# First sums of weight blocks: an accumulating transfer onto a second load in place of VectorE

**Profiler page.** The page is one execution under the profiler, slowest core; times in us unless marked ns, Lnnn a source line. Parts: engine busy times, 40 slices in busy tenths (PEclk is TensorE's granted clock), DMA queues, the critical chain, the costliest instruction groups (busy, mean ns, idle before and its releaser), DMA issues.

```text
span 2383.7 us, 30664 instructions
## 1 busy us (share of the span) xinstructions
PE 2365.5 (99%) x12503; PEld 2035.0 (85%) x12503; DVE 1710.3 (72%) x2383; ACT 1185.8 (50%) x1649; POOL 25.7 (1%) x60
## 2 busy tenths in 40 slices
PE   9999999999999999999999999999999999999998
PEld 8988888888888888888899888888888888888886
DVE  6776566678867867867787765666788678678686
ACT  4545444455545445445455454444554454454453
POOL 2000000000000000000000000000000000000001
PEclk9999999999999999999999999999999999999999
DMA  9554554746655655665645555556466656656553
GB/s 329 197 195 159 177 172 164 245 144 219 218 184 177 216 183 184 212 192 188 226 166 200 176 166 187 161 193 211 149 225 212 192 191 198 194 192 196 190 191 114
DMA packets 201372, 458.01 MB, mean 192 GB/s; under 512 B 7488, under 2 KB 12912, under 8 KB 200080
## 3 DMA queue, kind: packets, MB, share of 16 engines
q1 hardware_dynamic: 199616, 444.91, 56.6%
q0 software_dynamic: 1616, 11.14, 1.2%
HBM read 452.35 MB, written 3.67 MB: 191 GB/s over the span
## 4 chain that ended last, share of the span: by engine, by line
PE 96%; DVE 2%; ACT 1%; issue 0%; DMA 0%; SPq 0%; DVEq 0%; ACTq 0%
PE pw L612 33%; PE pw L615 16%; PE pw L669 7%; PE pw L668 7%; PE pw L667 7%; PE pw L627 6%; PE pw L629 6%; PE pw L628 6%; PE pa L860 1%; PE pa L667 1%; PE pa L669 1%; PE pa L668 1%; DVE w_lo L1296 1%; ACT w_hi L1020 1%; PE pa L741 0%; PE pa L774 0%
## 5 line engine op out<-in xcount | busy, mean ns | idle before, releaser
L1296 DVE TENSOR_TENSOR w_lo<-raw,w_hi 128x1024 fp32r<-128x1024 f32 (+1 forms) x804 | 956.4, 1204 | 449.7 <-ACT w_hi L1020 440.7
L1020 ACT ACTIVATE w_hi<-raw 128x1024 fp32r<-128x1024 f32 (+1 forms) x804 | 827.0, 1042 | 805.2 <-PE pw L615 416.7
L612 PE MATMUL pw<-act_a,w_hi 128*128 128x512 f32 (+1 forms) x3456 | 1064.8, 389 | 0.9 <-DVE ikw L1527 0.7
L615 PEld LDWEIGHTS pw<-act_a,w_lo 128*128 128x128 f32 x3456 | 645.7, 188 | 130.6
L615 PE MATMUL pw<-act_a,w_lo 128*128 128x256 f32 (+1 forms) x3456 | 671.0, 275 | 0.0
L612 PEld LDWEIGHTS pw<-act_a,w_hi 128*128 128x128 f32 x3456 | 527.2, 189 | 2.8 <-DVE ikw L1527 1.5
L667 PE MATMUL pw<-w_hi,act_b 128*128 128x512 f32 x728 | 283.3, 389 | 0.0
L668 PE MATMUL pw<-w_lo,act_b 128*128 128x512 f32 x728 | 283.2, 389 | 0.0
L669 PE MATMUL pw<-w_hi,act_b 128*128 128x512 f32 x728 | 283.2, 389 | 0.0
L1028 ACT ACTIVATE half<-pw 128x256 f32<-128x256 f32 (+1 forms) x216 | 81.3, 376 | 170.7 <-PE pw L615 170.7
L669 PEld LDWEIGHTS pw<-w_hi,act_b 128*128 128x128 f32 x728 | 136.6, 188 | 28.3
(11 more groups left out here) (239 smaller groups left out, 2047.3 us busy)
## 6 DMA issues: line engine op xcount, KB each, us to landing
raw<-in_w_up_dram SPq DMA_DIRECT2D x128, 1024.0 KB, 5.3
raw<-in_w_down_dram SPq DMA_DIRECT2D x128, 1024.0 KB, 5.6
raw<-in_w_in_dram SPq DMA_DIRECT2D x124, 1024.0 KB, 5.1
raw<-in_w_out_dram SPq DMA_DIRECT2D x32, 1024.0 KB, 5.0
work<-in_ln_g_dram POOLq DMA_DIRECT2D x4, 1024.0 KB, 5.7
work<-in_ln_b_dram POOLq DMA_DIRECT2D x4, 1024.0 KB, 9.3
raw<-in_w_in_dram SPq DMA_DIRECT2D x7, 512.0 KB, 9.2
out_dram<-y SPq DMA_DIRECT2D x8, 256.0 KB, 2.3
```

Of the source, the lines that this page charges most:

```text
L612: nc.tensor.matmul(both, hi[:, i, cols], act_a[:, k, :, FROM[c]:SEQ], start=(k == 0), stop=False)
L615: last = nc.tensor.matmul(pw[:, b, n_tok:2 * n_tok], lo[:, i, cols], act_a[:, k, 0, FROM[c]:SEQ], start=False, stop=(k == KT - 1))
L1020: nc.scalar.activation(unit_hi(c, u)[:, i:, :], raw_unit(c, u)[:, i:, :], ACT.Copy) \
L1296: V.tensor_tensor(unit_lo(c, u)[:, i:, :], raw_unit(c, u)[:, i:, :], unit_hi(c, u)[:, i:, :].bitcast(F32), ALU.subtract).then_inc(lo_ready, 1)
```

**Timings so far.**

- median of 3 runs: 2385.3 us (2385.29 to 2385.57)
- profiled execution: 2385.41 us, span 2383.7 us
- TensorE busy: 2365.5 us (99%), granted clock 0.998
- VectorE busy: 1710.3 us (72%)
- ScalarE busy: 1185.8 us (50%)
- GpSimd busy: 25.7 us (1%)
- moved by DMA: 458.01 MB, mean 192 GB/s
- chain that ended last: TensorE 96%, VectorE 2%, ScalarE 1%

**Computes.**

```python
for l in range(DEPTH):
    m = hybrid_mixer(x, ...)
    x = layer_norm(ALPHA * x + m, ln1_g[l], ln1_b[l])
    hdn = jnp.square(jax.nn.relu(x @ w_up[l]))              # (256, 8192)
    x = layer_norm(ALPHA * x + hdn @ w_down[l], ln2_g[l], ln2_b[l])
```

**Patch.** The two first sums of a slot are no longer made by VectorE. SyncE loads one pair of blocks a second time into a buffer, and GpSimd's queue adds the other pair onto it with an accumulating transfer. The two slots of a chunk have a buffer each: `v_r` and `half`. Since the transfer adds, the signs of the forms and of what is added to y change with it. VectorE still makes the second sums.

```diff
-        sums_13 = v_r[:]
+        sums_13 = [v_r[:], half[:].rearrange("p h t -> p (h t)").rearrange("p (i n) -> p i n", n=COLS)]
...
+            def load_sums(c, i, src, n0):
+                if i == 0:
+                    sp.wait_ge(forms_ready, QUARTERS * (c // NC) + (c % NC - MLP0) // Q_CHUNKS + 1)
+                    if PAIRS_BEFORE[c] > 0:
+                        d = max(d for d in range(c) if FIRST[d])
+                        sp.wait_ge(lo_ready, slot_end(d, SEVEN_SLOTS[d][0]))
+                else:
+                    sp.wait_ge(lo_ready, BASE[c] + PAIR + 1)
+                k = pair_row(c, SEVEN_SLOTS[c][i])
+                nc.sync.dma_start(sums_13[i], src[:, k:k + PAIR_STEP + 1:PAIR_STEP, (n0 + 1) * COLS:(n0 + 2) * COLS]) \
+                    .then_inc(sums_landed[i], 16)
...
+                            if FIRST[c] and s == 0:
+                                load_sums(c, 0, w[layer, quarter], n0)
                             load(c, s, w[layer, quarter, :, rows, cols])
+                            if SECOND[c] and s == 0:
+                                load_sums(c - 1, 1, w[layer, quarter], n0)
...
+            def add_sums(c, i):
+                quarter, j = divmod(c % NC - MLP0, Q_CHUNKS)
+                k, n0 = pair_row(c, SEVEN_SLOTS[c][i]), j - UPS
+                pool.wait_ge(sums_landed[i], 16 * (PAIRS_BEFORE[c] + 1))
+                nc.gpsimd.dma_start(sums_13[i].rearrange("p i n -> p (i n)"),
+                                    down_v[c // NC, quarter, :, k, n0 * COLS:(n0 + 2) * COLS], accum_op=ALU.add) \
+                    .then_inc(sums_added[i], 16)
...
                 load_ln(layer, ln2_g, ln2_b)
+                for c in range(layer * NC, (layer + 1) * NC):
+                    if FIRST[c]:
+                        add_sums(c, 0)
+                        add_sums(c, 1)
...
-                if s in SEVEN_SLOTS[c] and part in (1, 2):
-                    act.wait_ge(sums_ready, 2 * sevens_before(c, s) + part)
+                if s in SEVEN_SLOTS[c] and part == 1:
+                    act.wait_ge(sums_added[SEVEN_SLOTS[c].index(s)], 16 * (PAIRS_BEFORE[c] + 1))
+                if s in SEVEN_SLOTS[c] and part == 2:
+                    act.wait_ge(sums_ready, sevens_before(c, s) + 1)
...
-                V.tensor_tensor(sums_13, raw[:, at + 1:at + 4:2, :], raw[:, at:at + 2, :], ALU.subtract).then_inc(sums_ready, 1)
-                dve.wait_ge(sums_ready, n + 1)
-                did(V.tensor_tensor(sums_24[:, 0, :], raw[:, at + 3, :], sums_13[:, 0, :], ALU.subtract))
-                steps.wait()
-                V.tensor_tensor(sums_24[:, 1, :], raw[:, at + 2, :], sums_24[:, 0, :], ALU.subtract).then_inc(sums_ready, 1)
+                i = SEVEN_SLOTS[c].index(s)
+                if i > 0:
+                    dve.wait_ge(lo_ready, slot_end(c, SEVEN_SLOTS[c][0]) - 1)
+                dve.wait_ge(sums_added[i], 16 * (PAIRS_BEFORE[c] + 1))
+                did(V.tensor_tensor(sums_24[:, 0, :], raw[:, at + 3, :], sums_13[i][:, 0, :], ALU.add))
+                steps.wait()
+                V.tensor_tensor(sums_24[:, 1, :], raw[:, at + 2, :], sums_24[:, 0, :], ALU.add).then_inc(sums_ready, 1)
...
-                    did(V.tensor_tensor(forms[:, 1], forms[:, 0], early[:, :, 0:P], ALU.subtract))
+                    did(V.scalar_tensor_tensor(out=forms[:, 1], in0=forms[:, 0], scalar=-1.0, in1=early[:, :, 0:P],
+                                               op0=ALU.mult, op1=ALU.subtract))
...
-                    did(add_part(c, n, 1, part_b))
+                    did(add_part(c, n, 1, part_b, ALU.subtract))
```

More of the change, by code:

```diff
@@ L293, in build @@
         hid_ready = sem("hid_ready")
+        sums_landed = [sem(f"sums_landed{w}") for w in range(PAIR)]
+        sums_added = [sem(f"sums_added{w}") for w in range(PAIR)]
         sums_ready = sem("sums_ready")
@@ L402, in raw_unit @@
             if s in SEVEN_SLOTS[c]:
-                return (raw[:, LOAD * s:LOAD * (s + 1):2, :], sums_13, sums_24, raw[:, LOAD * s + 3:LOAD * (s + 1), :])[part]
+                return (raw[:, LOAD * s:LOAD * (s + 1):2, :], sums_13[SEVEN_SLOTS[c].index(s)], sums_24, raw[:, LOAD * s + 3:LOAD * (s + 1), :])[part]
             at = LOAD * s + PAIR * part
@@ L576, in load_ln @@
                     nc.gpsimd.dma_start(dst, src[layer:layer + 1, :].broadcast_to([P, D])).then_inc(ln_landed, 16)
+            down_v = w_down.rearrange("l (q k p) n -> l q p k n", p=P, q=QUARTERS)
+            def add_sums(c, i):
[5 more added lines that the diff above has]
+                    .then_inc(sums_added[i], 16)
             for layer in range(DEPTH):
@@ L1302, in sum_weights @@
                 at = LOAD * s
-                n = 2 * sevens_before(c, s)
-                if s - 1 in SEVEN_SLOTS[c]:
-                    dve.wait_ge(lo_ready, slot_end(c, s - 1) - 1)
-                V.tensor_tensor(sums_13, raw[:, at + 1:at + 4:2, :], raw[:, at:at + 2, :], ALU.subtract).then_inc(sums_ready, 1)
-                dve.wait_ge(sums_ready, n + 1)
-                did(V.tensor_tensor(sums_24[:, 0, :], raw[:, at + 3, :], sums_13[:, 0, :], ALU.subtract))
+                i = SEVEN_SLOTS[c].index(s)
[3 more added lines that the diff above has]
+                did(V.tensor_tensor(sums_24[:, 0, :], raw[:, at + 3, :], sums_13[i][:, 0, :], ALU.add))
                 steps.wait()
-                V.tensor_tensor(sums_24[:, 1, :], raw[:, at + 2, :], sums_24[:, 0, :], ALU.subtract).then_inc(sums_ready, 1)
+                V.tensor_tensor(sums_24[:, 1, :], raw[:, at + 2, :], sums_24[:, 0, :], ALU.add).then_inc(sums_ready, 1)
             def sum_hidden(step_):
@@ L1320, in sum_hidden @@
                     steps.wait()
-                    did(V.tensor_tensor(forms[:, 0], late[:, :, P:SEQ], early[:, :, P:SEQ], ALU.add))
+                    did(V.tensor_tensor(forms[:, 0], late[:, :, P:SEQ], early[:, :, P:SEQ], ALU.subtract))
                     did(V.tensor_tensor(forms[:, 2], early[:, :, 0:P], early[:, :, P:SEQ], ALU.subtract))
@@ L1324, in sum_hidden @@
                     steps.wait()
-                    did(V.tensor_tensor(forms[:, 1], forms[:, 0], early[:, :, 0:P], ALU.subtract))
+                    did(V.scalar_tensor_tensor(out=forms[:, 1], in0=forms[:, 0], scalar=-1.0, in1=early[:, :, 0:P],
+                                               op0=ALU.mult, op1=ALU.subtract))
                     steps.wait()
-                    V.tensor_tensor(forms[:, 3], late[:, :, 0:P], forms[:, 1], ALU.subtract).then_inc(forms_ready, 1)
+                    V.tensor_tensor(forms[:, 3], late[:, :, 0:P], forms[:, 1], ALU.add).then_inc(forms_ready, 1)
             def split_forms(layer, quarter):
@@ L1334, in split_forms, with add_part @@
                 V.tensor_tensor(forms_lo, forms, forms_hi.bitcast(F32), ALU.subtract).then_inc(forms_lo_ready, 1)
-            def add_part(c, n, t, part):
+            def add_part(c, n, t, part, op=ALU.add):
                 piece = y[:, t, n * COLS:(n + 1) * COLS]
@@ L1340, in add_part @@
                     dve.wait_ge(offset_done, TT * LOADS * (c // NC * 2 + 1))
-                    return V.scalar_tensor_tensor(out=piece, in0=piece, scalar=ALPHA, in1=part, op0=ALU.mult, op1=ALU.add)
-                return V.tensor_tensor(piece, piece, part, ALU.add)
+                    return V.scalar_tensor_tensor(out=piece, in0=piece, scalar=ALPHA, in1=part, op0=ALU.mult, op1=op)
+                return V.tensor_tensor(piece, piece, part, op)
             def take_seven(c, n, step_):
@@ L1359, in take_seven @@
                     piece = y[:, 1, n * COLS:(n + 1) * COLS]
-                    V.tensor_tensor(piece, piece, pa[:, 1, :], ALU.add).then_inc(seven_free, 1)
-                    did(add_part(c, n, 0, part_a))
+                    V.tensor_tensor(piece, piece, pa[:, 1, :], ALU.subtract).then_inc(seven_free, 1)
+                    did(add_part(c, n, 0, part_a, ALU.subtract))
                     did(add_part(c, n - 1, 1, part_b))
```

**After the run.** The edit cost 3.4% of the run time.

The changed kernel takes 2466.7 us, against 2385.4 us before: 1.034 times as long (95% interval 1.0328 to 1.0353). It was forecast at 2394 us.

A forecast was written before the change was run, and what follows sets the result against it. The prediction took TensorE, busy for 99% of the span, to bound the kernel. It set 17 us lost in new waits against 5 us won, 12 slower, and named 2394 us, with a range of 2379 to 2418.

The forecast's parts named there:

- what could be won: TensorE's one wait, at a quarter's first down chunk, 8 times 0.5 us, plus a little for the restart: 4 to 6 us.
- where it would hurt: Each chunk's second slot: its load waits for the third unit's low half, leaving 8.8 us for load and add.
- the first slot's being free: Each chunk's first slot: its load is asked for a chunk ahead and should be in time.
- the length of the chain of load and add: Second slot's transfers: 4 us for the half-megabyte load and 6 for the add, 10 us against 8.8.
- the slack of 8.8: In the chunk shown, from the low half's end at about 585.2 us to about 594.0, when the transfer must have landed.
- the prediction's own sum: Second slot: TensorE 1.2 us short, 14 times, 17 us lost; 5 us won; 12 slower.
- a wait was priced at its own length: TensorE's new waits at the second slot: 1.2 us each, 14 times, 17 us lost, with nothing counted for products behind them.
- the same shortage in all 14 chunks: Second slots: 1.2 us short 14 times, if the other chunks have the same slack as the one shown.
- an add of 9 us: Second slot's accumulating transfer: if it takes 9 us instead of 6, the loss passes 50 us.

**Why the prediction was wrong.**

**The main cause.** The sum of a chunk's second seven-product slot lands too late, because its load is not asked for until its buffer, `half`, is free, and the add can't start until that load has landed. That gives 60.0 us of TensorE's waits (4.0 before), and a granted clock that falls to 0.50 in or behind 11 of these 14 waits gives 24.8 us more; together 80.8 us of the 81.4 by which the span grew. With the second buffer placed where the load could be issued a chunk ahead, and the transfers otherwise the same, the kernel took 2379.2 us against 2385.5 before.

**Right: what could be won.** The prediction read 4 to 6 us off the only place where TensorE waited. With both pairs of transfers in time the kernel gained 6.3 us (ratio 0.9974, interval 0.9963 to 0.9984), just above that: the 4.0 us of TensorE's waits at that place were gone, and TensorE was busy 2.3 us less (2363.2 against 2365.5).

**Right: where it would hurt, and the first slot's being free.** The prediction put the danger at the second slot of each pair's first chunk and gave its two transfers 8.8 us, from the end of the low half that frees the buffer to the moment at which VectorE must start. In the profile after, all 14 long waits stand there, and none at the first slot.

**Wrong: the length of the chain of load and add.** The prediction estimated 4 us for the load and 6 for the add from a megabyte's median of 5.6 and 5.7 us. This is the step that failed first. Measured medians are 5.6 and 7.6; in the chunk that it read, 6.5 and 7.7 with 0.3 between them, 14.4 us in all. The chain missed the slack of 8.8 by 5.6 us and not by 1.2, and TensorE's wait there measured 5.9. The prediction named what lengthens the chain, the next weights and the reading of the destination, but gave them too little. Two runs show how much each takes. With the next chunk's weights held back until the add had landed, load and add took 4.5 and 5.5 us and the kernel 2407.4: the prediction's 10 us is about what the chain takes without those weights, with the DMA engines 53% to 59% busy around it. In the changed kernel they are 82% and 83% busy in the two halves of the chain (586 to 593 and 593 to 600 us). With plain loads in place of the adds, GpSimd's transfer took 5.0 us and not 7.6, and the kernel 2418.1: accumulating costs 2.6 us. These two parts may overlap and needn't add up; both changes together weren't run.

By the measured medians, with 0.3 us between the transfers, the prediction's own sum would have been 4.7 us short, 14 times, 66 us; the waits measured 60.0. So this term alone carries the time past the range. As written, the sum (12 us slower) gives 2397 us, where the prediction named 2394.

The two transfers have to stand in series. The Trainium skill, "DMA: Bandwidth & Descriptors", section "Rules for kernel authors", says that an accumulating transfer reads its destination and writes it later, so that another write of the same bytes in between is lost, and asks to wait for the earlier transfer's semaphore. No run here shows what happens without that wait.

**Wrong: a wait was priced at its own length.** The prediction counted only the time in which TensorE stands still, and put what comes behind it at nothing, without a reason. After the eight waits of 4.8 to 5.9 us, in the first down chunk of each quarter (j = 4), the clock was at the lower of its two levels every time, and products followed each other at 0.43 us in place of 0.23. With three of the six shorter waits, behind which the clock fell too, this is the 24.8 us of longer busy time. With the wait filled by 242 products that the kernel has no use for, the clock stayed at 1.00 and the kernel took 2441.9 us in place of 2466.7. The Trainium skill, "TensorE: Matmul & The Clock Gate", section "HAM oscillation — how this bites in real kernels", describes this: a wait for DMA between groups of matmuls drops the clock to half, and the next group starts cold. The trace agrees, with 0.50 granted in the 6 us from 602 to 608; after 3 of the 14 waits, of 2.8 to 3.1 us, the clock stayed at 1.00.

**Wrong, but small: the same shortage in all 14 chunks.** The prediction took the slack of one chunk for all, with an "if". In the six later chunks (j = 6) TensorE waited 2.8 to 3.6 us, in the eight chunks j = 4 4.8 to 5.9.

The prediction said itself that an add of 9 us, with its load of 4 a chain of 13, would cost over 50 us. The measured medians make 13.2. That sentence sized the risk better than the range, whose upper end was 2418 us.

**What to carry to other kernels.**

Before a sum is moved from an engine to an accumulating transfer, add up two landings in series (load, then add), at the times that transfers of this size take while the weights stream, and compare them with the time from the event that frees the buffer to the moment at which the sum is wanted. If it doesn't fit, look for a buffer that is free earlier: here the same transfers went from 81 us lost to 6 us won by that alone. And count a new wait of TensorE by more than its length: here 60.0 us of waits cost another 24.8 us in slow products.

**What the runs showed of the hardware that was not expected.**

- An accumulating transfer of 512 KB on GpSimd's queue took 7.6 us to land (median of 14) where a plain one took 5.0, and GpSimd was busy 0.84 us issuing it against 0.53 for the plain one.
- The clock didn't follow the length of the wait alone. Of the six shorter waits, those of 3.63, 3.38 and 2.96 us were followed by slow products, those of 3.09, 3.02 and 2.78 us were not. Two of them in TensorE's timeline after:

```profile
835.46 0.47 PE L702 MATMUL pa<-w_hi,act_b 128*128 128x512 f32 x1 [3.02 <-DVE w_lo L1333]
836.23 0.40 PE L702 MATMUL pw<-w_hi,act_b 128*128 128x512 f32 x1
836.92 0.40 PE L702 MATMUL pa<-w_hi,park 128*128 128x512 f32 x1
...
2058.51 0.47 PE L702 MATMUL pa<-w_hi,act_b 128*128 128x512 f32 x1 [2.96 <-DVE w_lo L1333]
2059.46 0.63 PE L702 MATMUL pw<-w_hi,act_b 128*128 128x512 f32 x1
2060.74 0.63 PE L702 MATMUL pa<-w_hi,park 128*128 128x512 f32 x1
```

After the wait of 3.02 us the groups of three products start 0.77 and 0.69 us apart; after that of 2.96 us, 0.95 and 1.28. In these two cases the shorter wait was the dearer. Two other runs show that shorter waits can cost too. With the next weights held back, a wait of 1.81 us was followed by 0.50 granted (from 1795.7 to 1797.7 us) and one of 2.46 us by 1.00; with plain loads in place of the adds, four of the 14 waits, of 2.38 to 2.53 us, were followed by slow products.
